# Expert slots filled by a gather of stored token rows, in place of a scatter into a zeroed area

**Profile.** The page is one execution under the profiler, slowest core; times in us unless marked ns, Lnnn a source line. Parts: engine busy times, 40 slices in busy tenths (PEclk is TensorE's granted clock), DMA queues, the critical chain, the costliest instruction groups (busy, mean ns, idle before and its releaser), DMA issues.

```text
span 797.4 us, 13179 instructions
## 1 busy us (share of the span) xinstructions
PE 745.5 (93%) x4244; PEld 572.3 (72%) x4245; DVE 573.8 (72%) x725; ACT 433.7 (54%) x486; POOL 47.3 (6%) x87
## 2 busy tenths in 40 slices
PE   1799999999999999799978799999999999999986
PEld 0477878778787877488855588888888888888642
DVE  0375574837466573875668689999999998899697
ACT  5333241432434142733454588888888888888513
POOL 3000000000000000020006600000000000000130
PEclk9979999999999999999999999999999999999999
DMA  8946294959669494710079887877999999997563
GB/s 311 353 156 196 102 299 167 362 133 322 185 242 276 166 357 167 267 31 1 1 298 386 304 341 314 331 272 296 381 413 407 392 395 393 408 402 316 211 238 132
DMA packets 95850, 213.85 MB, mean 268 GB/s; under 512 B 4618, under 2 KB 55882, under 8 KB 89683
## 3 DMA queue, kind: packets, MB, share of 16 engines
q1 hardware_dynamic: 92948, 203.07, 69.5%
q0 software_dynamic: 2880, 10.49, 3.5%
HBM read 181.56 MB, written 44.56 MB: 284 GB/s over the span
## 4 chain that ended last, share of the span: by engine, by line
PE 84%; DVE 6%; DMA 3%; SPq 2%; ACT 2%; issue 1%; POOL 0%; POOLq 0%; DVEq 0%; ACTq 0%
PE z L1152 39%; PE fill_ps L1882 21%; PE z L1882 7%; PE z L1116 6%; PE z L1922 3%; DMA w_pair<-in_sb_w_qkv 2%; PE z L1251 2%; SPq L1411 2%; PE z L1794 2%; PE fill_ps L1800 2%; PE fill_ps L1116 1%; PE fill_ps L1152 1%; PE fill_ps L1284 1%; DVE ew_a L1713 1%; DMA slots_in<-h_tok,row_i 1%
## 5 line engine op out<-in xcount | busy, mean ns | idle before, releaser
L515 DVE TENSOR_TENSOR w_lo<-exp_w,w_hi 128x1024 fp32r<-128x1024 f32 x208 | 248.5, 1223 | 30.4 <-ACT w_hi L511 28.8
L511 ACT ACTIVATE w_hi<-exp_w 128x1024 fp32r (+1 forms) x208 | 218.0, 1058 | 51.8 <-PE z L1152 51.1
L1152 PE MATMUL z<-w_hi,x_slotT_hi 128*128 128x512 f32 x288 | 118.1, 410 | 2.8 <-ACT x_slotT_hi L745 1.3
L1152 PE MATMUL z<-w_lo,x_slotT_hi 128*128 128x512 f32 x288 | 113.9, 395 | 0.0
L1152 PE MATMUL z<-w_hi,x_slotT_lo 128*128 128x512 f32 x288 | 91.1, 397 | 0.1
L1882 PE MATMUL fill_ps<-h_hi,wp_hi 128*128 128x512 f32 x192 | 77.8, 405 | 0.9 <-DVE h_lo L1640 0.9
L1882 PE MATMUL fill_ps<-h_lo,wp_hi 128*128 128x512 f32 x192 | 77.4, 403 | 0.0
L1882 PE MATMUL fill_ps<-h_hi,wp_lo 128*128 128x512 f32 x192 | 76.7, 400 | 0.0
L1574 ACT ACTIVATE ew_w<-z 128x1536 f32<-128x1536 f32 (+1 forms) x16 | 22.1, 1424 | 90.3 <-PE z L1922 90.3
L1152 PEld LDWEIGHTS z<-w_hi,x_slotT_hi 128*128 128x128 f32 x288 | 54.5, 189 | 20.8 <-DVE w_lo L515 6.1
L1152 PEld LDWEIGHTS z<-w_hi,x_slotT_lo 128*128 128x128 f32 x288 | 54.3, 189 | 13.4 <-DVE x_slotT_lo L954 0.5
(11 more groups left out here) (324 smaller groups left out, 1233.2 us busy)
## 6 DMA issues: line engine op xcount, KB each, us to landing
exp_w<-in_exp_w_gate SPq DMA_DIRECT2D x18, 2048.0 KB
exp_w<-in_exp_w_up SPq DMA_DIRECT2D x18, 2048.0 KB
exp_w<-in_exp_w_down SPq DMA_DIRECT2D x18, 2048.0 KB
ada_w<-in_ada_w SPq DMA_DIRECT2D x12, 2048.0 KB, 11.1
slots_in<-zeros SPq DMA_DIRECT2D x7, 2048.0 KB, 13.0
w_pair<-in_sb_w_qkv SPq DMA_DIRECT2D x24, 512.0 KB, 5.3
slots_out<-y_slot SPq DMA_DIRECT2D x17, 512.0 KB, 9.6
x_slot<-slots_in SPq DMA_DIRECT2D x16, 512.0 KB, 9.2
```

The costliest lines, as they stand in the source:

```text
L511: act.activation(w_hi[:, u % RING, :].unsqueeze(1), raw_unit(b, u), ACT.Copy).then_inc(hi_ready, 1)
L515: dve.tensor_tensor(w_lo[:, u % RING, :].unsqueeze(1), raw_unit(b, u), w_hi[:, u % RING, :].bitcast(F32).unsqueeze(1), ALU.subtract).then_ ...
L1152: return pe.matmul(out, lhsT, rhs, start=start, stop=stop, skip_group_check=True)
```

**Starting point.**

- median of 3 runs: 796.55 us (796.51 to 797.99)
- span of the profiled execution: 797.4 us
- PE busy: 745.5 us (93%)
- DVE busy: 573.8 us (72%)
- ACT busy: 433.7 us (54%)
- POOL busy: 47.3 us (6%)
- moved by DMA: 213.85 MB
- chain that ended last: PE 84%, DVE 6%, DMA 3%, SPq 2%, ACT 2%
- zero stores to `slots_in`: 7 of 2048 KB, issued at 70.9 to 285.1 us
- indirect scatters to `slots_in`: 10, issued at 421.6 to 433.7 us

**Computes.**

```python
def _grouped_moe(h, router_w, router_bias, w_gate, w_up, w_down):
    t = h.reshape(-1, D_MODEL)                       # D_MODEL = 1024
    s = jax.nn.sigmoid((t @ router_w).astype(jnp.float32))
    sel = (s + router_bias).reshape(-1, N_GROUPS, EXPERTS_PER_GROUP)   # 4 groups of 4
    gidx = jnp.argmax(jnp.sum(lax.top_k(sel, TOP_K)[0], axis=-1), axis=-1)
    within = jnp.take_along_axis(sel, gidx[:, None, None], axis=1)[:, 0]
    _, loc = lax.top_k(within, TOP_K)                # 2 experts of the group
    eidx = gidx[:, None] * EXPERTS_PER_GROUP + loc
    wsel = jnp.take_along_axis(s, eidx, axis=-1)
    wsel = wsel / jnp.sum(wsel, axis=-1, keepdims=True)
    gates = jnp.sum(jax.nn.one_hot(eidx, N_EXPERTS) * wsel[..., None], axis=1)
    out = jnp.zeros_like(t)
    for e in range(N_EXPERTS):                       # 16 experts, hidden width 512
        he = jax.nn.silu(t @ w_gate[e]) * (t @ w_up[e])
        out = out + gates[:, e:e + 1] * (he @ w_down[e])
    return out
```

**Change tried.**

- The zero stores to `slots_in` (14 MB), the ten scatters and `slots_in` itself go. `h2_tok` is stored once, in token order, to `h2_rows`: four stores by SyncE as the tiles come, the last by GpSimd.
- Slot 0: one VectorE comparison (128x640) makes `first_pick` in bf16; ten small products with token numbers (lane, and tile times 128) give the ids of slot 0; GpSimd gathers the rows to `x_slot`.
- Other slots: VectorE makes a one-hot of the row within the slot (`row_pick`, 128x1280 bf16) and two bf16 tables of ids (128x260); TensorE gives all the id lists with 20 small products between units 1 and 2 of slot 0's gate half. GpSimd gathers every slot from them, those from the fourth on in a loop of its own.
- The table of slots and experts is made one slot per partition by VectorE and turned into a row by four small products, later in the order. Gate arithmetic, the two `gate2` rows (`spread(6)`, `spread(7)`) and weight units are moved around it.

```diff
+        for t in range(NT - 1):
+            sp.wait_ge(h2_ready, t + 1)
+            sp.dma_start(h2_rows[t * P:(t + 1) * P, :], h2_tok[:, t, :]).then_inc(h2_stored, 16)
         sp.wait_ge(proj_ready, 2 * NT)
...
-        sp.wait_ge(scattered, 16 * 2 * NT)
-        sp.wait_ge(x_slotT_mm, 1)
-        sp.dma_start(y_slot[:, :], slots_in[P:2 * P, :]).then_inc(second_loaded, 16)
-        sp.dma_start(x_slot[:, :], slots_in[2 * P:3 * P, :]).then_inc(x_slot_loaded, 16)
...
+        pool.dma_start(h2_rows[NTP * P:TOK, :], h2_tok[:, NTP, :]).then_inc(last_h2_stored, 16)
         pool.iota(lane[:, :], pattern=[[1, P]], base=0, channel_multiplier=0).then_inc(lane_set, 1)
-        pool.wait_ge(zeros_stored, 32 * (NPAIR - 1))
-        pool.wait_ge(rows_known, 1)
-        for t in range(NT):
-            for r in range(2):
-                pool.indirect_dma_start(out=slots_in[:, :], out_offset=bass.IndirectOffsetOnAxis(ap=row_i[:, t, r:r + 1], axis=0),
-                                        in_=h2_tok[:, t, :], in_offset=None).then_inc(scattered, 16)
+        pool.iota(part_i[:, :], pattern=[[0, 1]], base=0, channel_multiplier=1).then_inc(lane_set, 1)
+
+        def gather_rows(buf, ids, done):
+
+            pool.indirect_dma_start(out=buf[:, :], out_offset=None, in_=h2_rows[:, :],
+                                    in_offset=bass.IndirectOffsetOnAxis(ap=ids, axis=0)).then_inc(done, 16)
+
+        pool.wait_ge(first_ids_known, 1)
+        pool.wait_ge(h2_stored, 16 * NTP)
+        pool.wait_ge(last_h2_stored, 16)
+        gather_rows(x_slot, first_ids[:, 0:1], first_loaded)
+
+        pool.wait_ge(slot_ids_known, 1)
+        gather_rows(y_slot, slot_ids[:, 1:2], second_loaded)
+        pool.wait_ge(x_slotT_mm, 1)
+        gather_rows(x_slot, slot_ids[:, 2:3], x_slot_loaded)
         pool.wait_ge(slots_known, 1)
         m = pool.value_load(slot_tab[0:1, TAB_N:TAB_N + 1], min_val=NE - 2, max_val=MAX_SLOTS - 2)
         pool.wait_ge(gates_known, 2)
-        pool.wait_ge(x_slotT_mm, 1)
+        pool.wait_ge(slot_ids_mm, 1)
...
+        with pool.Fori(1, m) as j:
+            pool.wait_ge(x_slotT_mm, j + 2)
+            pool.tensor_copy(next_ids[:, :], slot_ids[:, bass.ds(j + 2, 1)]).then_inc(next_ids_set, 1)
+            pool.wait_ge(next_ids_set, j)
+            pool.nop(nofuse=True)
+            gather_rows(x_slot, next_ids[:, 0:1], x_slot_loaded)
+        pool.wait_ge(zeros_stored, 16 * (NPAIR - 1))
...
-        for r in (6, 7):
-            act.wait_ge(rows_mm, r + 1)
-            act.activation(gate2[:, r - 6, :], pair_ps(r), ACT.Copy).then_inc(rows_kept_act, 1)
         act.wait_ge(exp_loaded[0], 16)
         for u in range(RING):
             hi_unit(act, 0, u)
-        for c in range(2):
-            act.wait_ge(first_mm, c + 1)
-            act.activation(x_first[:, 512 * c:512 * c + 512], zb(2 + c), ACT.Copy).then_inc(first_kept, 1)
+        for i, r in enumerate((7, 6)):
+            act.wait_ge(rows_mm, 7 + i)
+            act.activation(gate2[:, r - 6, :], pair_ps(r), ACT.Copy).then_inc(rows_kept_act, 1)
         act.wait_ge(x_slotT_mm, 1)
         act.activation(x_slotT_hi[:, :, :], z[:, 2048:3072].rearrange("p (k c) -> p k c", c=P),
                        ACT.Copy).then_inc(x_hi_ready, 1)
-        act.wait_ge(slots_known, 1)
-        m = act.value_load(slot_tab[0:1, TAB_N:TAB_N + 1], min_val=NE - 2, max_val=MAX_SLOTS - 2)
...
-            dve.tensor_scalar(first_pick[:, t, :], lane_f[:, :], first_at[:, t:t + 1], None, ALU.is_equal).then_inc(first_ready, 1)
+        dve.tensor_tensor(first_pick[:, :, :], lane_f[:, :].unsqueeze(1).to_broadcast([P, NT, P]),
+                          first_at.unsqueeze(2).to_broadcast([P, NT, P]), ALU.is_equal).then_inc(first_ready, 1)
         step(dve.tensor_copy(count[:, :], fill_ps[:, 1, NT * NE:(NT + 1) * NE]))
         step(dve.tensor_tensor(over[:, :, :], count[:, :].unsqueeze(2).to_broadcast([P, NE, NT]),
-                               limits[:, :].unsqueeze(1).to_broadcast([P, NE, NT]), ALU.is_gt))
+                               limits[:, 0:NT].unsqueeze(1).to_broadcast([P, NE, NT]), ALU.is_gt))
         step(dve.tensor_reduce(n_slots[:, :], over[:, :, :], AX_X, ALU.add))
+        dve.wait_ge(first_ids_mm, 1)
+        dve.tensor_copy(first_ids[:, :], zb(1, 0, 1)).then_inc(first_ids_known, 1)
         step(dve.tensor_scalar(count[:, :], n_slots[:, :], 1.0, float(P), ALU.max, ALU.mult))
+        dve.wait_ge(hi_ready, 1)
+        lo_unit(dve, 0, 0)
         step(dve.tensor_tensor_scan(base[:, :], ones_e[:, :], count[:, :], 0.0, ALU.mult, ALU.add))
         step(dve.tensor_tensor(base[:, :], base[:, :], count[:, :], ALU.subtract))
 
@@ -923,39 +953,50 @@
         step(dve.tensor_reduce(row_f[:, :, 1], rows[:, :, :], AX_X, ALU.max))
         step(dve.tensor_tensor(sel[:, :, :], rows[:, :, :], r_tmp[:, :, :], ALU.add))
         step(dve.tensor_reduce(row_f[:, :, 0], sel[:, :, :], AX_X, ALU.min))
-        dve.tensor_copy(row_i[:, :, :], row_f[:, :, :]).then_inc(rows_known, 1)
-        for u in range(2):
-            dve.wait_ge(hi_ready, u + 1)
-            lo_unit(dve, 0, u)
...
+        dve.wait_ge(hi_ready, 2)
+        lo_unit(dve, 0, 1)
+
+        slots = [P, NT * 2, MAX_SLOTS + 1]
+        row_in, slot_at = row_at[:, :], r_tmp[:, 0, 0:NT * 2]
+        row_all = row_f[:, :, :].rearrange("p t r -> p (t r)")
+        low, high = (v[:, :, :, :].rearrange("p t r s -> p (t r) s") for v in (id_low, id_high))
+        step(dve.tensor_copy(row_in, row_all))
+        step(dve.tensor_scalar(row_in, row_in, P - 1, None, ALU.bitwise_and))
+        step(dve.tensor_tensor(row_pick[:, :, :, :].rearrange("p t r c -> p (t r) c"),
+                               lane_f[:, :].unsqueeze(1).to_broadcast([P, NT * 2, P]),
+                               row_in.unsqueeze(2).to_broadcast([P, NT * 2, P]), ALU.is_equal))
+        dve.wait_ge(x_hi_ready, 1)
+        dve.tensor_tensor(x_slotT_lo[:, :, :], z[:, 2048:3072].rearrange("p (k c) -> p k c", c=P),
+                          x_slotT_hi[:, :, :].bitcast(F32), ALU.subtract).then_inc(x_slotT_kept, 1)
+        step(dve.tensor_tensor(slot_at, row_all, row_in, ALU.subtract))
+        step(dve.tensor_tensor(high, limits[:, :].unsqueeze(1).to_broadcast(slots),
+                               slot_at.unsqueeze(2).to_broadcast(slots), ALU.is_equal))
+        step(dve.tensor_scalar(low, high, part_f[:, 0:1], None, ALU.mult))
+        dve.tensor_tensor(id_high[:, :, :, :].rearrange("p t r s -> p t (r s)"), id_high[:, :, :, :].rearrange("p t r s -> p t (r s)"),
+                          limits[:, 0:NT].unsqueeze(2).to_broadcast([P, NT, 2 * (MAX_SLOTS + 1)]),
+                          ALU.mult).then_inc(id_rows_ready, 1)
+        dve.wait_ge(hi_ready, 3)
+        lo_unit(dve, 0, 2)
+        dve.wait_ge(slot_ids_mm, 1)
+        dve.tensor_copy(slot_ids[:, :], zb(1, 0, MAX_SLOTS + 1)).then_inc(slot_ids_known, 1)
+        dve.wait_ge(hi_ready, 4)
+        lo_unit(dve, 0, 3)
...
+        step(dve.tensor_scalar(ended[:, :], slot_end[:, :], part_f[:, 0:1], None, ALU.is_le))
+        step(dve.tensor_reduce(table_T[:, 0:1], ended[:, :], AX_X, ALU.add))
+        step(dve.tensor_scalar(table_T[:, 1:2], table_T[:, 0:1], 2.0, float(NE), ALU.add, ALU.min))
+        step(dve.tensor_scalar(table_T[:, 2:3], table_T[:, 1:2], float(NE - 1), None, ALU.min))
+        step(dve.tensor_scalar(table_T[:, 0:1], table_T[:, 0:1], float(NE - 1), None, ALU.min))
+        step(dve.tensor_tensor(ended[:, 0:NE - 1], ended[:, 0:NE - 1], fetch_w[:, :], ALU.mult))
+        step(dve.tensor_reduce(table_T[:, 3:4], ended[:, 0:NE - 1], AX_X, ALU.add))
+        step(dve.tensor_scalar(table_T[:, 3:4], table_T[:, 3:4], 16.0, 16.0, ALU.add, ALU.mult))
+        dve.tensor_tensor(table_T[:, 3:4], table_T[:, 3:4], table_T[:, 0:1], ALU.add).then_inc(table_T_ready, 1)
...
         rest_of_up(0, range(1))
+        dve.wait_ge(table_mm, 1)
+        dve.tensor_copy(slot_tab[0:1, 0:TAB_N], fill_ps[0:1, 1, 128:128 + TAB_N]).then_inc(slots_known, 1)
+        step(dve.tensor_reduce(tok1[:, :], s_e[:, :, :], AX_X, ALU.add))
+        step(dve.reciprocal(tok1[:, :], tok1[:, :]))
+        step(dve.tensor_tensor(s_e[:, :, :], s_e[:, :, :], tok1[:, :].unsqueeze(2).to_broadcast([P, NT, NE]), ALU.mult))
+        gate_of(0, sel)
+        rest_of_up(0, range(1, 2))
         gate_of(1, rows)
-        rest_of_up(0, range(1, RING))
+        rest_of_up(0, range(2, RING))
...
+        pe.wait_ge(first_ready, 1)
+        for t in range(NT):
+            for i in (0, 1 + t):
+                mm = acc(zb(1, 0, 1), first_pick[:, t, :], id_parts[:, i:i + 1], start=(t == 0 and i == 0),
+                         stop=(t == NT - 1 and i > 0))
+        mm.then_inc(first_ids_mm, 1)
+        pe.wait_ge(h2T_kept, 4)
+        spread(7)
+        spread(6)
...
-        pe.wait_ge(rows_kept_act, 4)
-        for c in range(2):
-            for t in range(NT):
-                pe.wait_ge(first_ready, t + 1)
```

(98 more changed lines are left out.)

**Forecast.** The prediction took slot 1's gate-half start as what counts: 448.9 us before less 447.3 after, a gain of 1.6 us carried unchanged to the end, giving 794.9 us, range 791.8 to 798.4.

**After the run.** Run time went up by 1.1%.

The changed kernel took 805.82 us (median of 4 runs, 803.12 to 809.03) against 796.53 us before. The ratio is 1.0107, 95% interval 1.0086 to 1.0129: slower by some 8.5 us of 797 (the medians differ by 9.3), where 1.6 us less had been forecast. The profiled execution was the quickest of the four (803.12 us, span 801.3). The two profiled spans differ by 3.9 us only, so this profile shows the change as milder than it is on the whole.

A forecast was written before the change was run, and what follows sets the result against it.

The forecast's parts named there:

- Slot 0 hardly moves: Start of slot 0: gathered rows ready at about 426 us, against the turn at 426.71 us before.
- the losing case: Slot 0's gather lands 4 us later, TensorE's clock falls, ending near 799 us; slower was given 0.20.
- VectorE's work between the weight units: Slot 0's gate half: id tables, slot table and gates, about 4.5 us, between the low parts of the weight units.
- That nothing changes in the loop but the source of the rows: Loop of slots: TensorE stays busy without a break, and only where the rows come from changes.
- The second slot's gather off the path: Before slot 1: the second gather starts near 434 us and lands near 440, before it is wanted.
- No gain from the dropped zero stores: During attention: no zero store lies on the chain, so dropping 14 MB should give nothing back.
- The strongest way to the other side: First gather shares queues with weights, lands 4 us later, clock falls, near 799 us; slower was given 0.20.

The follow-up runs named there:

- the transfers freed: Changed kernel with the last token tile stored by SyncE ahead of expert weights, and the second expert's weights held until slot 0's rows landed: 799.39 us, 1.0022.
- the first filled kernel: Changed kernel with 26 unused TensorE products added, 10 behind the last router product and 16 behind the two gate rows: 807.45 us, ratio 1.0117.
- the three costs taken away: Changed kernel with slot 0 by products again, VectorE's slot table and gates before its slot 0 wait, GpSimd's gather loop moved up: 796.22 us, 0.9983.

**Why the prediction was wrong.**

The forecast was 794.9 us (791.8 to 798.4), a gain; measured were 805.8 us against 796.5. The main cause is that slot 0's rows, which TensorE had formed from data on the chip, now had to pass through memory in two transfers in series, a store of the last token tile and a gather, while 2 MB weight loads filled the DMA queues. With slot 0 put back on its products, and the two gate rows back ahead of the choice of experts, the kernel took 800.23 us (ratio to before 1.0038, in place of 1.0107: 5.5 us back). With the gather kept but the last store ahead of the weights, and the second expert's weights held until the gather had landed, it took 799.39 us (1.0022: 6.8 us back), and the store landed in 3.0 us in place of 11.4, the gather in 6.1 in place of 7.7 to 11.4.

In this order the ratios split the 8.5 us (at 797 us for 1): slot 0's route 1.0107 to 1.0038, 5.5 us; then VectorE's work moved early and GpSimd's loop moved up, 1.0038 to 0.9983, 4.4 us; the kernel with all three is 1.4 us below the kernel before, and its interval, 0.9963 to 1.0003, just holds 1. In another order the shares would differ, as the bullets on the clock and on VectorE show.

Step by step:

- **"Slot 0 hardly moves": this step failed.** It had slot 0's rows ready at about 426 us, no later than the turn before. It priced one transfer, 5.95 us from the row of the last scatter before the change, and left out that the gather waits for the last token tile's store. That row was also no price for a transfer beside weights: from 433.71 to 439.66 us the DMA engines of the kernel before moved 1.58 MB, all of it on the queue of the scatters and none on SyncE's, which loads the weights. In the changed kernel the store was asked for at 406.02 us, when 4 MB of weights had been asked for some 6 us earlier, and took 11.41 us; the gather took 7.70. From the last tile to slot 0's turn 20.5 us passed, against 18.0. Even that was a lucky run: in three profiles of kernels with the same transfers the gather took 10.8, 11.3 and 11.4 us, and the stretch 24.6 us where nothing ahead of the turn had been touched. The forecast time of the rows, about 426 us, looks right only because that execution was 3.0 us ahead from the start.
- **The clock was named for the losing case and left out of the sum: this failed too.** Before, the spreads of two gate rows and the fp32 products that formed slot 0 (ten in the program, 20 instructions in the trace) kept TensorE busy through the router's last steps, and the granted clock was 1.00 from 409 to 426 us. After, TensorE idled 4.45 us for the choice of experts and 3.72 us for the rows, and the mean granted clock over 406 to 434 us was 0.62, much of it at 0.50, the lower of the two levels (1.2 GHz).

  In this execution it had been at 0.50 once already, from 406 to 408 us, behind an idle 2.45 us that the kernel before has as well, there with the clock at 1.00; that first fall is not the change's. By 408 to 410 us it was back at 0.99; behind the 4.45 us, from 412 to 420, it was at 0.50 again; the kernels with VectorE's work early and with the transfers freed, which have this wait too, had 0.59 and 0.58 there, against 1.00 before the change. The turn took 1.95 us in place of 1.16, and ScalarE and VectorE fell behind too, since ScalarE may split the next unit only when TensorE has used the last. With idle stretches filled by products whose results are unused, the clock was 1.00, and the stretch from the turn to slot 1's first product was 21.6 us, not 26.5. The time of the whole did not follow (807.45 and 808.60 us in two such kernels): the filling overran in one and left 6.11 us idle in the other, and the rows came later in both. So the low clock follows from the waits, and its own share of the whole time is open.

  The Trainium skill ("TensorE: Matmul & The Clock Gate", Why this matters for your kernels) advises against idle gaps between bursts of matmuls. The trace agrees for the 4.45 and 3.72 us, behind both of which the clock fell to 0.50. For short gaps it is mixed: the clock was at 0.50 from 444 to 449 us behind waits of 0.98, 1.24 and 0.94 us for VectorE, but in the first filled kernel it stayed at 1.00 over waits of 0.99, 1.24 and 1.17 us in the same places.
- **VectorE's work between the weight units: right at full clock; what was missed is what it costs at the low one.** From slot 0's rows to the first up unit some 11.6 us were forecast (426 to 437.6) and 14.9 passed (426.02 to 440.92); from the first up unit to the last, 7.2 us and 8.9 (440.92 to 449.80). With the transfers freed, with the same VectorE work and the clock at 1.00 from 424 to 437 us, it was 12.0 us (424.67 to 436.68) and 7.5 (436.68 to 444.17), near the forecast. The whole stretch from the turn to slot 1, 26.5 us in the changed kernel, was 21.6 to 22.3 in three kernels that kept this work in its place and had full clock in the turn and the gate half. With the slot table and gate sums moved into VectorE's idle wait it was 20.0 us, with the clock at about 0.5 up to 441 us, and with that, slot 0 by products and the loop moved up, at full clock, 18.7 us. So the two costs feed each other. VectorE's table begins only behind the id lists, which TensorE's slow units delayed (VectorE stood idle for 2.34 us for them), and the up units wait for VectorE. The kernel with VectorE's work moved early took 803.78 us (1.0066, 3.3 us less, with intervals that overlap a little). This work could have gone into the 6.8 us for which VectorE stood idle ahead of slot 0.
- **That nothing changes in the loop but the source of the rows: this step failed, by 0.8 to 2.9 us where it struck.** GpSimd now gathers every later slot too, and its arithmetic for the last rows stands ahead of that loop. In five of the six experiments' profiles TensorE stood 0.8 to 2.9 us for the loop's first gather; with the loop moved up there was no such wait. In the changed kernel's own profile it landed in time (in 4.7 us, issued at 463.82, for a turn at 477.36), so how often it costs there isn't known.
- **The second slot's gather off the path: right.** It was issued at 435.75 us and landed in 5.0 us, about as forecast (434 to 440), and TensorE turned it at once when it came to it.
- **No gain from the dropped zero stores: borne out as far as it goes.** Without these stores the last token tile was ready at 408.5 to 410.2 us in five profiles and at 405.7 and 406.6 in two, against 408.7 with them. The kernel with the three costs taken away kept that saving, and its interval still holds 1.
- **The strongest way to the other side was the one that happened,** a late gather and a fallen clock, but it was priced at 2.5 us (799 against 796.5), where 8.5 to 9.3 came. It too left out the store ahead of the gather.

**What to carry to other kernels.**

A row that goes through memory costs two transfers in series, and each is priced by what is in its queues at that moment: look up who asked for megabytes in the 10 us before, and not a median landing. When a big product that makes such a trip needless is taken out as waste, ask also what kept TensorE's clock up in that place. Work of other engines belongs in the wait that a change opens, and a helper's loop that feeds the main path stands best ahead of the helper's side work.

**What the runs showed of the hardware.**

- A 512 KB store landed in 11.4 us behind 4 MB of weights in flight (on GpSimd's queue) and in 3.0 us ahead of them (on SyncE's); gathers of 512 KB, all on GpSimd's queue, took 5.0 to 11.7 us. While the 11.4 us ran the DMA engines moved 426 GB/s, some 4.9 MB, so the store was a tenth of what went through. The Trainium skill ("DMA: Bandwidth & Descriptors", Queues, rings and completion order) says that each DMA engine takes turns between queues packet by packet, and that a completion is signalled only when that engine's earlier writes, of its other queues too, have landed. The store's 11.4 us show that being on another queue did not let it past; which of the two rules lies behind that, no run here shows.
- GpSimd's five comparisons for the last rows took 4.88 us before and 6.73 and 7.41 us in the changed kernel and in the one with slot 0 by products, the same instructions. VectorE split weights beside them in all three; why they took longer is not shown.
